# Attention units packed into 20 groups of up to 512 columns, with the turns one group behind the scores

**Trace summary.** One profiled execution on the slowest core, in us unless ns is written; L12 is line 12 of the kernel. 1 busy time (PEld: TensorE's weight loads), 2 busy tenths in 40 slices (PEclk: granted clock), 3 DMA queues, 4 the chain that ended last, 5 costly groups with the idle time before them and its releaser, 6 DMA issues. The chain is left out here.

```text
span 3139.2 us, 73891 instructions
## 1 busy us (share of the span) xinstructions
PE 2974.8 (95%) x30734; PEld 2778.4 (89%) x30734; DVE 1851.6 (59%) x3394; ACT 1316.9 (42%) x2337; POOL 92.7 (3%) x162
## 2 busy tenths in 40 slices
PE   7988899999999999899999989999999888999998
PEld 7875589999999889799999989999989655899997
DVE  5346557636577766676365767636543566576364
ACT  3236544424355533343243874324332465443242
POOL 0001100000000000100000000000000111000000
PEclk9989999999999999999999989999999999999999
DMA  7634414222332111342223323232366343242222
GB/s 209 218 104 155 136 48 164 74 104 89 78 94 82 39 29 35 122 167 88 101 84 79 101 70 140 97 105 89 79 178 226 116 144 115 74 148 87 101 79 75
DMA packets 158642, 339.33 MB, mean 108 GB/s; under 512 B 58885, under 2 KB 93317, under 8 KB 146453
## 3 DMA queue, kind: packets, MB, share of 16 engines
q1 hardware_dynamic: 148116, 291.71, 29.6%
q0 software_dynamic: 8704, 41.95, 3.8%
q10 hardware_dynamic: 1536, 1.60, 0.2%
HBM read 318.27 MB, written 32.12 MB: 112 GB/s over the span
## 5 line engine op out<-in xcount | busy, mean ns | idle before, releaser
L624 ACT ACTIVATE ffn_pre_sb<-all_ps 128x520 f32<-128x520 f32 x168 | 101.8, 606 | 563.5 <-DVE ffn_inner_lo_sb L706 288.6
L688 DVE SCALAR_TENSOR_TENSOR ffn_conv_sb<-ffn_pre_sb,ffn_conv_w_sb,ffn_conv_sb 128x512 f32<-128x512 f32 x176 | 132.2, 751 | 307.9 <-ACT ffn_conv_sb L626 307.9
L267 PE MATMUL all_ps<-all_x_hi_sb,all_first_hi_sb 128*128 128x260 f32 x1328 | 281.6, 293 | 18.6 <-PEq L91 10.8
L543 PE MATMUL all_ps<-all_x_hi_sb,ffn_w_hi_sb 128*128 128x260 f32 x1408 | 283.2, 282 | 0.0
L543 PE MATMUL all_ps<-all_x_hi_sb,ffn_w_lo_sb 128*128 128x260 f32 x1408 | 282.9, 282 | 0.0
L543 PE MATMUL all_ps<-all_x_lo_sb,ffn_w_hi_sb 128*128 128x260 f32 x1408 | 281.8, 281 | 0.0
L267 PE MATMUL all_ps<-all_x_lo_sb,all_first_hi_sb 128*128 128x260 f32 x1328 | 267.6, 283 | 2.9 <-issue 2.9
L267 PE MATMUL all_ps<-all_x_hi_sb,all_first_lo_sb 128*128 128x260 f32 x1328 | 267.8, 283 | 0.0
L543 PE MATMUL all_ps<-all_x_hi_sb,all_first_hi_sb 128*128 128x260 f32 x1280 | 257.9, 283 | 7.2 <-DVE all_first_lo_sb L663 4.0
L543 PE MATMUL all_ps<-all_x_hi_sb,all_first_lo_sb 128*128 128x260 f32 x1280 | 257.8, 283 | 0.0
L543 PE MATMUL all_ps<-all_x_lo_sb,all_first_hi_sb 128*128 128x260 f32 x1280 | 256.5, 282 | 0.0
(11 more groups left out here) (533 smaller groups left out, 6864.1 us busy)
## 6 DMA issues: line engine op xcount, KB each, us to landing
ffn_raw_sb<-ffn_w_in SPq DMA_DIRECT2D x44, 1024.0 KB, 4.8
all_first_raw_sb<-ffn_w_in SPq DMA_DIRECT2D x40, 1024.0 KB, 4.8
nsa_ring_sb<-sel_pages SPq DMA_DIRECT2D x152, 128.0 KB, 2.5
nsab_page_slot_sb<-cmp_pages SPq DMA_DIRECT2D x64, 256.0 KB
all_xn_t_sb<-cmp_pages SPq DMA_DIRECT2D x64, 256.0 KB, 3.7
all_first_raw_sb<-nsa_w_in SPq DMA_DIRECT2D x28, 512.0 KB, 5.7
all_first_raw_sb<-ffn_w_out SPq DMA_DIRECT2D x16, 768.0 KB, 4.2
ffn_raw_sb<-ffn_w_out SPq DMA_DIRECT2D x16, 768.0 KB, 4.3
```

The costliest lines, as they stand in the source:

```text
L267: mm = pe.matmul(out(h), w, x[:, h * H:(h + 1) * H], start=start and k == 0, stop=stop and k == 2)
L543: mm = pe.matmul(psf[:, bank + h, 0:H], wp[w[0]][:, w[1]:w[1] + P], xp[:, h * H:(h + 1) * H], start=start and k == 0, stop=stop and k == 2)
L624: act.activation(pre[:, s, vg, 2:2 + N].rearrange("p (h n) -> p h n", h=2), src, ACT.Copy)
L688: own.did(dve.scalar_tensor_tensor(y[:, 0:T], x[:, 1:1 + T], w[1], y[:, 0:T], ALU.mult, ALU.add))
```

**Old kernel.**

| what | value |
|---|---|
| time, median of 3 runs | 3151.04 us (3148.36 to 3151.2) |
| the profiled execution | 3140.86 us, span 3139.2 us |
| mean granted TensorE clock | 0.986 |
| busy over the span | PE 95%, DVE 59%, ACT 42%, POOL 3% |
| scores' maxima, first and last start | 220.6 and 2680.0 us (two layers, 64 each) |
| place L2941, 128 columns, x29 | 274 ns |
| rest L3038, 128 columns, x29 | 280 ns |
| copy on VectorE L3032, 512 columns, x8 | 682 ns |
| reciprocal L3016 and gate product L3019, x31 each | 168 and 166 ns |
| scaling L3024, 512 columns, x16 | 487 ns |
| 220 to 420 us: ScalarE copy L2935 waits for the turn L2795 | 66.0 us, 64 times |
| 220 to 420 us: VectorE maxima L3007 wait for the mask product L2784 | 65.8 us, 33 times |

**Computes.**

```python
# per branch: 16 heads of width 64, 4 key/value heads; causal mask
s  = einsum('btgjd,bgtkld->bgjtkl', qf, kg);  p  = softmax(where(m, s, NEG))
o_s = einsum('bgjtn,bgtnd->btgjd', p, vg)
sw = einsum('btgjd,blgd->bgjtl', qf, kw);     pw = softmax(where(mw, sw, NEG))
o_w = einsum('bgjtl,blgd->btgjd', pw, vw)
# merge
o = gates[..., 0, :, None] * o_c + gates[..., 1, :, None] * o_s + gates[..., 2, :, None] * o_w
y = o.reshape(B, T, NSA_Q) @ w_out
```

**Patch.** The 32 units are put into 20 groups: eight with one unit of 512 columns, four with two units of 256 columns, and eight with a unit of 128 and one of 384 columns. A group's two branches use the four score banks. The scores of both branches are issued back to back, the turns one group behind, the values two groups behind. Every turn and every copy of a turned block covers 512 columns; ScalarE copies bank 4 and VectorE bank 5, where ScalarE copied bank 5 too in every second step. Place and rest take a group at once. The sample work stands at other steps of the new numbering, and the projection starts ahead of the last turns.

```diff
-KEYS_AT = (4, 8, 14, 20, 26, 31)
-SOFTMAX_AT = 33
-TURNS_AT = (35, 36, 37)
-VALUES_AT = (38, 41, 44, 47, 50, 53)
-JOIN_AT = 55
-LAG = 3
+KEYS_AT = (2, 5, 8, 11, 14, 17)
+SOFTMAX_AT = 19
+TURNS_AT = (21, 23, 25)
+VALUES_AT = (27, 28, 30, 31, 33, 34)
+JOIN_AT = 36
...
-    units = [(i, t) for pair in ((0, 3), (1, 2)) for t in range(KT) for i in pair]
-    steps = 2 * len(units)
+    full = [[(3, t, 0)] for t in range(KT)]
+    halved = [[(1, t, 0), (1, t + 1, 2 * P)] for t in range(0, KT, 2)]
+    groups = [x for k in range(4) for x in (full[2 * k], halved[k], full[2 * k + 1])]
+    last = len(groups)
+    groups += [[(0, t, 0), (2, t, P)] for t in range(KT)]
+    steps = 2 * len(groups)
...
             def scores(s):
-                    pe.wait_ge(exped, 2 * (s - 1))
...
+                    pe.wait_ge(exped, s - 1)
+                for i, t, at in groups[s // 2]:
+                    (two key products and four mask products of each unit, at its columns)
             def turn(s):
-                    for kt in range(i + 1):
-                        mm = pe.transpose(ps[:, 4 + g2, kt * P:(kt + 1) * P], prob[s % 4][:, g2, kt * P:(kt + 1) * P], g.ident)
+                    for b in range(4):
+                        mm = pe.transpose(ps[:, 4 + g2, b * P:(b + 1) * P], prob[s % 4][:, g2, b * P:(b + 1) * P], g.ident)
...
             def project(kt):
-                pe.wait_ge(out_lo, len(units) - 2 * KT + 2 * kt + 2)
+                pe.wait_ge(out_lo, last + kt + 1)
...
+            for p in range(len(groups) + 2):                      # TensorE
+                if p < len(groups):
+                    scores(2 * p), scores(2 * p + 1)
+                if p == len(groups):
+                    pe.wait_ge(exped, steps)
+                    pe.wait_ge(s_lo, 1)
+                    for kt in range(3):
+                        project(kt)
+                if 1 <= p <= len(groups):
+                    turn(2 * p - 2)
+                for s in (2 * p, 2 * p + 1):
+                    if s % 2:
+                        if p >= 2:
+                            values(p - 2)
+                        if 1 <= p <= len(groups):
+                            turn(2 * p - 1)
...
+                    if s in KEYS_AT:
+                        sample_keys(KEYS_AT.index(s))
...
+                if p >= len(groups):
+                    for kt in range(*((3, 6), (6, 8))[p - len(groups)]):
+                        project(kt)
...
-            def copy_t(s, g2):                                    # ScalarE
+            def copy_t(s):
-                act.activation(prob_t[:, s % 4, g2, 0:(i + 1) * P], ps[:, 4 + g2, 0:(i + 1) * P],
-                               ACT.Copy).then_inc(copied[g2], 1)
+                act.activation(prob_t[:, s % 4, 0, :], ps[:, 4, :], ACT.Copy).then_inc(copied[0], 1)
...
+            for p in range(len(groups) + 2):                      # ScalarE
+                if p < len(groups):
+                    exps(2 * p)
+                if 1 <= p <= len(groups):
+                    copy_t(2 * p - 2)
+                if p < len(groups):
+                    exps(2 * p + 1)
+                if p >= 2:
+                    place(p - 2)
+                if 1 <= p <= len(groups):
+                    copy_t(2 * p - 1)
...
+            for p in range(len(groups) + 2):                      # VectorE
+                if 1 <= p <= len(groups):
+                    factors(p - 1)
+                    scale(2 * p - 2)
+                if p < len(groups):
+                    maxima(2 * p), maxima(2 * p + 1)
+                if 1 <= p <= len(groups):
+                    copy_t(2 * p - 2)
+                    scale(2 * p - 1)
+                if p >= 2:
+                    rest(p - 2)
+                if 1 <= p <= len(groups):
+                    copy_t(2 * p - 1)
```

More of the change, by code:

```diff
@@ L2694, in nsa_attend @@
         prob_t = shared(4 * 1024).rearrange("p (s a n) -> p s a n", s=4, a=2)
-        nmax = sc.sb("nmax", [P, 4, 2])
-        total = sc.sb("total", [P, 2, 2, 2])
-        factor = sc.sb("factor", [P, 2, 2, 2])
+        nmax = sc.sb("nmax", [P, 4, 2, 2])
+        total = sc.sb("total", [P, 2, 2, 4])
+        factor = sc.sb("factor", [P, 2, 2, 4])
         s_max = sc.sb("s_max", [P, 2])
@@ L2738, in nsa_attend, with outputs @@
         block = ctx.enter_context(nc.Block())
+        def outputs(y, u):
+            i, t, at = groups[u][0]
+            if len(groups[u]) == 1:
+                return y[:, t, i * P:(i + 1) * P], ps[:, 6, 0:P]
+            pair = (y[:, t:t + 2, i * P:(i + 1) * P] if i == 1
+                    else y[:, t, 0:T].rearrange("p (a b n) -> p a b n", a=2, b=2)[:, :, 0])
+            return pair, ps[:, 6, 0:2 * P].rearrange("p (a n) -> p a n", a=2)
         def sample_rows(y):
@@ L2772, in scores @@
             def scores(s):
-                i, t = units[s // 2]
                 if s >= 2:
-                    pe.wait_ge(exped, 2 * (s - 1))
[L2776 to L2780, removed]
+                    pe.wait_ge(exped, s - 1)
+                for i, t, at in groups[s // 2]:
                     for g2 in range(2):
                         half = slice(64 * g2, 64 * g2 + 64)
-                        lo = 64 if k != g2 else 0
-                        mm = pe.matmul(ps[:, 2 * (s % 2) + g2, i * P:(i + 1) * P], g.ident16[half, k, :],
-                                       g.causal16[half, k, :], start=False, stop=(k == 1))
+                        pe.matmul(ps[:, 2 * (s % 2) + g2, at:at + (i + 1) * P], v.qr[half, t, i * P:(i + 1) * P],
+                                  v.kv[half, 2 * (s % 2) + t // 4, 0:(i + 1) * P], start=True, stop=False)
+                    for k in range(2):
+                        for g2 in range(2):
+                            half = slice(64 * g2, 64 * g2 + 64)
+                            mm = pe.matmul(ps[:, 2 * (s % 2) + g2, at + i * P:at + (i + 1) * P], g.ident16[half, k, :],
+                                           g.causal16[half, k, :], start=False, stop=(k == 1))
                 mm.then_inc(scored, 1)
             def turn(s):
-                i, t = units[s // 2]
                 pe.wait_ge(scaled, s + 1)
@@ L2793, in turn @@
                         pe.wait_ge(copied[g2], s)
-                    for kt in range(i + 1):
-                        mm = pe.transpose(ps[:, 4 + g2, kt * P:(kt + 1) * P], prob[s % 4][:, g2, kt * P:(kt + 1) * P], g.ident)
+                    for b in range(4):
+                        mm = pe.transpose(ps[:, 4 + g2, b * P:(b + 1) * P], prob[s % 4][:, g2, b * P:(b + 1) * P], g.ident)
                     mm.then_inc(turned, 1)
             def values(u):
-                i, t = units[u]
                 if u >= 1:
                     pe.wait_ge(out_lo, u)
[L2802 to L2805, removed]
+                for x, (i, t, col) in enumerate(groups[u]):
+                    out = [ps[64 * g2:64 * g2 + 64, 6, x * P:(x + 1) * P] for g2 in range(2)]
                     for g2 in range(2):
-                        pe.wait_ge(copied[g2], 2 * u + br + 1)
-                    for kt in range(i + 1):
+                        pe.matmul(out[g2], v.values_c[:, t // 4, 2 * (t % 4) + g2, :], v.pct[:, i, t // 4, :],
+                                  start=True, stop=False)
+                    for br in range(2):
                         for g2 in range(2):
[L2810 to L2813, removed]
+                            pe.wait_ge(copied[g2], 2 * u + br + 1)
+                        for kt in range(i + 1):
+                            for g2 in range(2):
+                                at = 256 * br + 128 * (t // 4) + 64 * g2
+                                mm = pe.matmul(out[g2], v.vt[:, kt, at:at + 64],
+                                               prob_t[:, (2 * u + br) % 4, g2, col + kt * P:col + (kt + 1) * P],
+                                               start=False, stop=(br == 1 and kt == i))
                 mm.then_inc(valued, 1)
@@ L2884, in project @@
             def project(kt):
-                pe.wait_ge(out_lo, len(units) - 2 * KT + 2 * kt + 2)
+                pe.wait_ge(out_lo, last + kt + 1)
                 proj.pe_first(pe, kt)
[L2888 to L2911, removed]
-                        project(kt)
@@ L2913, in _ @@
-            for kt in range(2 * LAG, KT):
-                project(kt)
+            for p in range(len(groups) + 2):
[5 more added lines that the diff above has]
+                    for kt in range(3):
+                        project(kt)
+                if 1 <= p <= len(groups):
[6 more added lines that the diff above has]
+                            turn(2 * p - 1)
+                    if s == 1:
+                        new_scores()
+                    if s in KEYS_AT:
+                        sample_keys(KEYS_AT.index(s))
+                    if s in TURNS_AT:
+                        sample_turns(TURNS_AT.index(s))
+                    if s == TURNS_AT[2]:
+                        sample_new_turns()
```

(133 more changed lines are left out.)

**Outcome.** The kernel now needs 1.4% less time.

The kernel after takes 3105.48 us (median of 4 runs, 3100.48 to 3112.14), the one before 3151.05 us (3148.36 to 3151.2). The ratio is 0.9859 with a 95% interval of 0.9839 to 0.9879: 45.6 us, or 38 to 51 us, faster. The profiled executions differ by less, 3139.2 to 3110.5 us of span. The profile of before is quicker than its timed runs (3140.86 us, granted clock 0.986), that of after the slowest of its own (3112.14 us, 0.980); between the two layers' stages, in work that the diff leaves as it is, the profile of before took 2036.7 us and those of after and of the five experiments 2043.4 to 2047.8 us.

A forecast was written before the change was run, and what follows sets the result against it. One loop of maxima, exponentials, copies and scaling was to bound the attention stage: 169 us plus 24 us of sample work, 193 against 200 us per layer, 14 us saved in all. Forecast 3137 us, 8 in 10 between 3108 and 3160.

The forecast's parts named there:

- TensorE is the busiest engine: In the attention stage of two layers, TensorE was claimed busiest, 18.19 of 20 us, with VectorE at 13.00.
- drain ahead of turns that wait: In the attention stage, much of TensorE's busy time was claimed to be drain before turns waiting for scaled probabilities; no size given.
- 193 against 200 us saves 7 us per layer: Attention stage per layer: 193 us predicted after the change against about 200 us before, 14 us saved in all.
- the 200: Predicted length before the change of one layer's attention stage, about 200 us, from first maxima at 220.6 to about 420 us.
- the 193: Predicted length after the change of one layer's attention stage: 169 us of loop plus 24 us of sample work.
- 16 pairs of 11.43 us: Attention stage before: unit pairs without sample matmuls between, claimed to take 183 us of the about 200 us.
- 17 us of sample work: Attention stage before: the sample work was claimed to take some 17 us beside the pairs' 183 us.
- 8 x 7.5 + 12 x 9.1 = 169 us: Attention stage after: eight full groups at about 7.5 us and twelve two-unit groups at about 9.1 us, against 183 us before.
- 24 us for sample work: Attention stage after: 24 us added for sample matmuls between the second turn and the next scores, where little slack is left.
- the summed 7.1 us: Full group's loop from maxima to next maxima, instruction times summed to 7.1 us; TensorE's order was to stretch it to about 7.5.
- one loop of VectorE and ScalarE sets the pace: Attention stage after: maxima, exponentials, copies, place, rest, factors and scaling were claimed to set the pace, 169 us per layer.
- The way to a slower end: 2 MB value steps about every 7 us, loads estimated at 9.7 us each, stall TensorE: about 3163 us; slower had chance 0.23.

**Why the prediction was right in kind and wrong in size.**

The main cause of the measured gain: TensorE no longer breaks off at most turns. In the first layer's stage the profile lists 41 waits of it ahead of its 320 transposes (the turns) before and 11 after; transposes and waits took 76.6 us before and 56.0 us after, and the stage fell by 18.9 us (19.2 in the second layer). It takes the packing (32 units in 20 groups) and the order (a group's scores back to back, turns one group and values two groups behind) together. The order alone, on 32 single units, took 3148.0 us, as much as the kernel before, with 77.7 us for the turns; the packing alone, in the old order, took 3133.4 us, with 68.2 us; both together took 3105.5 us. With a whole group's scores and an earlier group's values between a group's exponentials and its turns, TensorE has work while VectorE scales, if the groups hold as much as each other and enough. With the order on single units, a turn of 512 columns stood waiting 1.29 us behind the scores of a unit with 128. Sorting the single units by size brought 11.4 us; the rest came only with the filled groups.

Point by point:

- That TensorE is the busiest engine and that much of its busy time is drain ahead of turns that wait: right in kind. Eight transposes took 1.09 us in one run and 1.32 us in two; in the stage the transposes' busy time fell by 9.7 us and the waits ahead of them by 10.9 us, so the drain is about half of what was gained there.
- That the kernel gets faster, by 14 us: the direction held, the size was a third, and 3105.5 us lies under the range of 3108 to 3160 us. The step that failed is a size, the base of the sum "193 against 200 us saves 7 us per layer". From the first scores to the third output tile of the projection the stage took 223.7 us before and 204.8 us after. Without the 14.8 us from the projection's first product to that tile before, taken off both, that is 208.9 against 190.0 us, so the 200 was 8.9 us too small and the 193 3.0 us too large.
- The 200 was 16 pairs of 11.43 us (one unit of 512 and one of 128 columns each, not two of each as the forecast words it) and 17 us of sample work, which was what was left up to a round edge at 420 us, where the last values were still to come. The first product of the projection stands at 426.17 us, so 26 us and not 17 are left beside the pairs.
- In the 193, 8 x 7.5 + 12 x 9.1 = 169 us for the loop and 24 us for sample work both missed, in opposite ways. From maxima to maxima a full group (one unit of 512 columns) without sample products took 6.98 us, near the summed 7.1 us and not stretched to 7.5, and a group of two units, with sample products inside, 8.67 us. An estimate from these two is 8 x 7.0 + 12 x 8.7 = 160 us, which leaves 30 of the 190.0 us for the rest. That the 193 came so near is luck in part.
- That one loop of VectorE and ScalarE sets the pace: half right. In a full group without sample products TensorE took 6.82 us with 0.17 us of waiting, about as long as the loop. Lengthening the loop by moving one scaling ahead of the maxima cost 17 us (12.5 us in the two stages), where by an estimate a loop alone in charge would have cost 36 to 50 us and TensorE alone under 8 us.
- Not foreseen, and against the change: behind the last scores the stage took 33.14 us and not 22.29. A part is 57 matmuls that moved there; but TensorE's idle time grew from 2.0 to 6.3 us, 3.94 us of it one wait for the scaling of the last group, and the granted clock was 0.65 from 392 to 396 us.
- The way to a slower end, value steps of 2 MB coming faster than the queues load them, was real but small: one wait of 4.76 us in the first layer and 5.45 us in the second, with the granted clock down to 0.50 and 0.52 behind them. With the value products spread differently the two stages were 11.9 us shorter, and the kernel took 3097.6 us, 7.9 us less, which is not clear of noise.
- The two stages' 38.1 us are at the lower edge of the measured 38 to 51 us. Where the rest of the median's 45.6 us lies was not found; no stretch outside the stages is changed by the diff.

**What to carry to other kernels.**

Where an in-order matrix engine waits for two others at each step, cover the wait by work of a neighbouring group, and make the groups alike in size first: the same order was worth nothing on unequal units and 28 us (3133.4 to 3105.5; 20 us in the two stages) on filled ones. To size such a change, add up the wait and the busy time of the instructions that break the stream, since the drain is in the busy time. Sum both sides over the same work, and read the base of the sum from the instructions that begin and end the stage, not from round windows.

**What the runs showed of the hardware that was not expected.**

One wait of 4.76 us for a load cost more than itself: the 32 matmuls of the samples' value products behind it ran from 357.56 to the next scores at 361.14 us, 3.6 us, at a granted clock of 0.50 to 0.69, where the group before took 1.93 us for as many. The trace of the kernel with these products spread, which waited 1.43 us in the first layer, shows 1.00 in the same stretches; in its second layer a wait of 2.19 us ended at 2595.01 us, and from 2596 to 2600 us the granted clock was 0.57. So a short wait was free in one place and not in the other.
